# The extra pass of an overfull expert: one-hot and bias selector built ahead, panels released singly, joins replaced by waits at first use

### What is the reference?

```python
N_EXPERTS, TOP_K, D_FF_2 = 32, 4, 1024
logits = xt @ router_w + router_b                    # xt: 256 tokens x 1024
top_vals, top_idx = lax.top_k(logits, TOP_K)
gates = jax.nn.softmax(top_vals, axis=-1)
...
hcat = xblk @ w_up[e] + b_up[e]                      # for the tokens of expert e
x_glu = jnp.minimum(hcat[:, 0::2], SWIGLU_LIMIT)
x_lin = jnp.clip(hcat[:, 1::2], -SWIGLU_LIMIT, SWIGLU_LIMIT)
act = x_glu * jax.nn.sigmoid(SWIGLU_ALPHA * x_glu) * (x_lin + 1.0)
y = act @ w_down[e] + b_down[e]                      # times the gate, summed per token
```

### What does the change do?

VectorE builds the one-hot and the bias selector of a possible extra pass in every dense pass, in tiles of their own; inside an extra pass it builds the one-hot of the next. The waits of `wait_for_expert` and the join at the end go; each engine waits where it first touches what another engine made, and ahead of the next expert's first scatter tile for VectorE's end of the extra pass. The extra pass's bias matmuls move ahead of the transposes of the gathered rows, the transposes of the gated one-hot ahead of those of the activations. Each panel has a step of its own and is released by itself. Left out below are the new semaphores' names, the first count of each step semaphore, the longer iota, and the two helpers' new argument, which picks the one-hot or the selector.

```diff
--- before.py
+++ after.py
...
@@ -1381,10 +1382,10 @@
         self.gate = sb("gate_of_token", [P, TT, NE + 1])
 
         self.brow = sb("b_up", [P, 512])
-        self.brow_of = sb("b_up_selector", [P, SLOTS])
+        self.brow_of, self.brow_x = (sb(n, [P, SLOTS]) for n in ("b_up_selector", "extra_b_up_selector"))
         self.same = sb("same_mod_32", [P, NE + 1])
-        self.iota = sb("iota", [P, T])
-        self.one_hot = sb("one_hot", [P, TT, SLOTS])
+        self.iota = sb("iota", [P, T + SLOTS])
+        self.one_hot, self.one_hot_x = (sb(n, [P, TT, SLOTS]) for n in ("one_hot", "extra_one_hot"))
         self.weighted = sb("gated_one_hot", [P, TT, P])
 
         self.scatter, self.scatter_x = (sb(n, [P, T], F32R) for n in ("scatter_matrix", "extra_scatter_matrix"))
...
@@ -1455,9 +1456,9 @@
         tokens = nc.values_load(m.cnt[0:1, bass.ds(e, 1)], min_val=0, max_val=T, engines=[G.engine])
         with G.If(tokens > SLOTS):
             with G.If(tokens < 2 * SLOTS + 1):
-                for step in (3, 4, 7):
+                for step in EXTRA_PANELS:
                     G.wait_ge(*extra_step(s, "pe", e, 1, step))
-                    G.sem_inc(s.released, 2)
+                    G.sem_inc(s.released, 1)
             with G.Else():
                 G.wait_ge(*extra_step(s, "pe", e, EXTRAS, EXTRA["pe"]))
                 G.sem_inc(s.released, 6)
@@ -1498,38 +1499,32 @@
         V.scalar_tensor_tensor(x[:, tt, :], x[:, tt, :], w[:, 1, tt:tt + 1], bias, ALU.mult, ALU.add).then_inc(s.ln_done, 1)
 
 
-EXTRA = {"pe": 9, "dve": 14, "act": 6}
+EXTRA = {"pe": 12, "dve": 12, "act": 6}
+EXTRA_PANELS = (3, 4, 5, 6, 9, 10)
 EXTRAS = T // SLOTS - 1
-
-
-def wait_for_expert(E, s, e):
-
-    for event, at, share in ((s.consumed, PANELS + 6, 6), (s.gathered, 2, 1), (s.scattered, 3, 2), (s.act_T, 2, 1),
-                             (s.gated_T, 2, 1), (s.gather_copied, 2, 1), (s.act_copied, 2, 1), (s.y_copied, 2, 1),
-                             (s.y_low, 2, 1), (s.gate_summed, 2, 1), (s.scatter_made, 2, 1), (s.built, 4, 2),
-                             (s.gated, 3, 2), (s.rows_copied, 2, 1), (s.rows_T, 2, 1), (s.u_taken, 2, 1),
-                             (s.activated, 2, 1), (s.selected, 2, 1), (s.summed, 3, 2)):
-        E.wait_ge(event, at + e * share)
 
 
 def extra_step(s, engine, e, i, n):
 
     steps = EXTRA[engine]
     sem = {"pe": s.extra_pe, "dve": s.extra_dve, "act": s.extra_act}[engine]
-    return sem, (n - steps) + i * steps + e * (EXTRAS * steps)
+    return sem, (n + 1 - steps) + i * steps + e * (EXTRAS * steps)
+
+
+def extra_before(E, s, engine, e, i):
+
+    E.wait_ge(*extra_step(s, engine, e, i, 0))
 
 
 def extra_passes(E, s, e, tokens, engine, one_pass):
 
     own = extra_step(s, engine, e, 1, 1)[0]
     with E.If(tokens > SLOTS):
-        wait_for_expert(E, s, e)
         E.sem_inc(s.settled, 1)
         with E.Fori(1, EXTRAS + 1) as i:
             with E.If(tokens > i * SLOTS):
                 one_pass(i)
-                for other in EXTRA:
-                    E.wait_ge(*extra_step(s, other, e, i, EXTRA[other]))
+                E.wait_ge(*extra_step(s, engine, e, i, EXTRA[engine]))
                 E.sem_inc(s.settled, 1)
             with E.Else():
                 E.sem_inc(own, EXTRA[engine])
...
@@ -1661,6 +1656,7 @@
             gather().then_inc(s.gathered, 1)
             M.wait_ge(s.y_low, 1 + e)
             M.wait_ge(s.summed, 1 + e * 2)
+            extra_before(M, s, "dve", e, 1)
             scatter_tile(0, m.scatter, m.y).then_inc(s.scattered, 1)
             M.wait_ge(s.activated, 2 + e)
             transpose_activated().then_inc(s.act_T, 1)
@@ -1683,27 +1679,34 @@
             dve_step = lambda n: extra_step(s, "dve", e, i, n)
             act_step = lambda n: extra_step(s, "act", e, i, n)
 
-            M.wait_ge(*dve_step(2))
-            gather().then_inc(s.extra_pe, 1)
+            extra_before(M, s, "dve", e, i)
+            extra_before(M, s, "act", e, i)
+            M.wait_ge(s.built_x, 2 + e * 2)
+            M.wait_ge(s.gate_summed, 2 + e)
+            M.wait_ge(s.scatter_made, 2 + e)
+            gather(m.one_hot_x).then_inc(s.extra_pe, 1)
+            M.wait_ge(s.u_taken, 2 + e)
+            M.wait_ge(s.selected_x, 1 + e)
+            up_bias(m.brow_x)
+            M.wait_ge(s.gather_copied, 2 + e)
             M.wait_ge(*act_step(1))
             transpose_rows().then_inc(s.extra_pe, 1)
-            M.wait_ge(*dve_step(3))
             M.wait_ge(*act_step(2))
-            up_bias()
-            up_panel(m.xg_x, odd, 0)
-            up_panel(m.xg_x, odd, 1).then_inc(s.extra_pe, 1)
-            up_panel(m.xg_x, odd, 2)
-            up_panel(m.xg_x, odd, 3).then_inc(s.extra_pe, 1)
-            M.wait_ge(*dve_step(7))
+            for j in range(4):
+                up_panel(m.xg_x, odd, j).then_inc(s.extra_pe, 1)
+            M.wait_ge(*dve_step(2))
+            transpose_weighted().then_inc(s.extra_pe, 1)
+            M.wait_ge(s.act_copied, 2 + e)
+            M.wait_ge(*dve_step(8))
             transpose_activated().then_inc(s.extra_pe, 1)
+            M.wait_ge(s.y_low, 2 + e)
+            M.wait_ge(*act_step(5))
+            for j in range(2):
+                down_panel(odd, j).then_inc(s.extra_pe, 1)
+            M.wait_ge(s.summed, 3 + e * 2)
             M.wait_ge(*dve_step(10))
-            transpose_weighted().then_inc(s.extra_pe, 1)
-            M.wait_ge(*act_step(4))
-            down_panel(odd, 0)
-            down_panel(odd, 1).then_inc(s.extra_pe, 1)
-            M.wait_ge(*dve_step(12))
             scatter_tile(0, m.scatter_x, m.y_x).then_inc(s.extra_pe, 1)
-            M.wait_ge(*dve_step(13))
+            M.wait_ge(*dve_step(11))
             scatter_tile(1, m.scatter_x, m.y_x).then_inc(s.extra_pe, 1)
 
         extra_passes(M, s, e, tokens, "pe", one_pass)
@@ -1713,6 +1716,7 @@
             expert(pair * 2 + odd, odd, pair)
 
     M.wait_ge(s.y_low, 1 + NE)
+    M.wait_ge(s.extra_dve, 1 + NE * EXTRAS * EXTRA["dve"])
     for tt in range(TT):
         M.wait_ge(s.summed, 1 + 2 * NE + tt)
         scatter_tile(tt, m.scatter, m.y).then_inc(s.scattered, 1)
...
@@ -1774,18 +1778,20 @@
 
         def one_pass(i):
             pe_step = lambda n: extra_step(s, "pe", e, i, n)
+            extra_before(A, s, "pe", e, i)
+            extra_before(A, s, "dve", e, i)
             A.wait_ge(*pe_step(1))
             A.activation(m.xrows[:], m.XR, ACT.Copy).then_inc(s.extra_act, 1)
             A.wait_ge(*pe_step(2))
             A.activation(m.xg_x[:], m.xT, ACT.Copy).then_inc(s.extra_act, 1)
-            A.wait_ge(*extra_step(s, "dve", e, i, 4))
+            A.wait_ge(*extra_step(s, "dve", e, i, 6))
             A.activation(m.sig, m.glu, ACT.Sigmoid, scale=SWIGLU_ALPHA).then_inc(s.extra_act, 1)
-            A.wait_ge(*pe_step(5))
+            A.wait_ge(*pe_step(7))
+            A.activation(m.unused[:, 0:T], m.GT, ACT.Copy, accum_out=m.slot_gate_x[:]).then_inc(s.extra_act, 1)
+            A.wait_ge(*pe_step(8))
             A.activation(m.actT[:], m.at4, ACT.Copy).then_inc(s.extra_act, 1)
-            A.wait_ge(*pe_step(6))
-            A.activation(m.unused[:, 0:T], m.GT, ACT.Copy, accum_out=m.slot_gate_x[:]).then_inc(s.extra_act, 1)
-            A.wait_ge(*extra_step(s, "act", e, i, 5))
-            A.wait_ge(*pe_step(7))
+            A.wait_ge(*extra_step(s, "act", e, i, 4))
+            A.wait_ge(*pe_step(10))
             A.activation(m.y_x[0][:], m.DN, ACT.Copy, scale=m.slot_gate_x[:]).then_inc(s.extra_act, 1)
 
         extra_passes(A, s, e, tokens, "act", one_pass)
...
@@ -1905,6 +1911,10 @@
         V.wait_ge(s.sig_done, 1 + e)
         V.tensor_tensor(m.glu, m.lin, m.sig, ALU.mult).then_inc(s.activated, 1)
         select_bias(e + 1).then_inc(s.selected, 1)
+
+        for one in choose(e, m.iota[:, SLOTS:2 * SLOTS], m.one_hot_x, False):
+            one.then_inc(s.built_x, 1)
+        select_bias(e, m.brow_x).then_inc(s.selected_x, 1)
         V.wait_ge(s.scattered, 2 + e * 2)
         add_tile(0).then_inc(s.summed, 1)
         V.wait_ge(s.scattered, 3 + e * 2)
@@ -1917,30 +1927,32 @@
         def one_pass(i):
             own = lambda n: extra_step(s, "dve", e, i, n)
             pe_step = lambda n: extra_step(s, "pe", e, i, n)
-            ids = m.iota[:, bass.ds(i * SLOTS, SLOTS)]
-            for one in choose(e, ids, m.one_hot, False):
+            ids, next_ids = (m.iota[:, bass.ds(n * SLOTS, SLOTS)] for n in (i, i + 1))
+            extra_before(V, s, "pe", e, i)
+            extra_before(V, s, "act", e, i)
+            V.wait_ge(s.gated_T, 2 + e)
+            V.wait_ge(s.built_x, 2 + e * 2)
+            for one in choose(e, ids, m.weighted, True):
                 one.then_inc(s.extra_dve, 1)
             V.wait_ge(*pe_step(1))
-            select_bias(e).then_inc(s.extra_dve, 1)
-            V.wait_ge(*pe_step(4))
+            for one in choose(e, next_ids, m.one_hot_x, False):
+                one.then_inc(s.extra_dve, 1)
```

(39 more changed lines are left out.)

### Where does the old version spend its time?

One profiled execution on the slowest core, in us unless ns is written; L12 is line 12 of the kernel. 1 busy time (PEld: TensorE's weight loads), 2 busy tenths in 40 slices (PEclk: granted clock), 3 DMA queues, 4 the chain that ended last, 5 costly groups with the idle time before them and its releaser, 6 DMA issues.

```text
span 1975.8 us, 22757 instructions
## 1 busy us (share of the span) xinstructions
PE 1809.3 (92%) x8651; PEld 984.3 (50%) x8652; DVE 651.8 (33%) x856; ACT 471.1 (24%) x592; POOL 52.7 (3%) x67
## 2 busy tenths in 40 slices
PE   7989998988899999998689999999999996999996
PEld 6769994475799877554423333332332332333332
DVE  4444442342544412553322222222222222222223
ACT  1435540131444304321011111111111111111111
POOL 0000001000000020230000000000000000000000
PEclk9989998999899999998799999999999998999998
DMA  7334552411455523330599999999999995999995
GB/s 259 138 140 178 187 197 87 148 65 44 155 185 184 200 92 127 128 124 4 220 377 393 429 428 429 428 430 428 429 429 429 428 429 208 375 429 428 429 429 227
DMA packets 84954, 536.97 MB, mean 272 GB/s; under 512 B 8736, under 2 KB 8840, under 8 KB 60328
## 3 DMA queue, kind: packets, MB, share of 16 engines
q1 hardware_dynamic: 79088, 531.64, 66.5%
q10 hardware_dynamic: 5816, 4.59, 0.8%
HBM read 535.17 MB, written 1.05 MB: 271 GB/s over the span
## 4 chain that ended last, share of the span: by engine, by line
PE 68%; DMA 22%; DVE 6%; ACT 2%; issue 2%; ACTq 0%; POOL 0%; SPq 0%; PEldq 0%; DVEq 0%; POOLq 0%
DMA expert_ring<-in_expert_w_up 22%; PE psA L1569 20%; PE psB L678 9%; PE psA L689 9%; PE psB L349 6%; PE psA L362 6%; PE psB L340 6%; PE psA L1074 2%; PE psA L1575 1%; PE psB L741 1%; PE psB L1598 1%; PE psB L324 1%; PE psB L1081 1%; PE psA L1560 1%; PE psA L790 1%
## 5 line engine op out<-in xcount | busy, mean ns | idle before, releaser
L1569 PE MATMUL psA<-expert_ring,gathered_T 128*64 128x512 f32 x1024 | 455.7, 598 | 29.7 <-DMA expert_ring<-in_expert_w_up 29.7
L1570 PE MATMUL psA<-expert_ring,gathered_T 128*64 128x512 f32 x1024 | 455.7, 598 | 0.0
L1569 PEld LDWEIGHTS psA<-expert_ring,gathered_T 128*64 128x64 f32 x1024 | 135.3, 137 | 343.6 <-issue 282.7
L1569 PE MATMUL psA<-expert_ring,activated_T 128*64 128x512 f32 x528 | 241.3, 600 | 2.5 <-ACT activated_T L1784 0.3
L1570 PE MATMUL psA<-expert_ring,activated_T 128*64 128x512 f32 x528 | 241.2, 600 | 0.0
L575 DVE TENSOR_TENSOR w_low<-panel_ring,w_high 128x2048 fp32r<-128x2048 f32 x64 | 146.5, 2292 | 171.8 <-ACT w_high L621 171.8
L621 ACT ACTIVATE w_high<-panel_ring 128x2048 fp32r<-128x2048 f32 x64 | 122.4, 1915 | 179.0 <-PE psB L678 105.0
L1900 DVE TENSOR_SCALAR normed<-psA 128x512 f32<-128x512 f32 x32 | 22.1, 692 | 403.9 <-PE psA L1570 403.9
L678 PE MATMUL psB<-hT_high,w_high 128*128 128x256 f32 x512 | 145.0, 283 | 2.5 <-DVE w_low L575 2.5
L678 PE MATMUL psB<-hT_high,w_low 128*128 128x256 f32 x512 | 144.9, 283 | 0.0
L678 PE MATMUL psB<-hT_low,w_high 128*128 128x256 f32 x512 | 144.9, 283 | 0.0
(11 more groups left out here) (404 smaller groups left out, 2293.5 us busy)
## 6 DMA issues: line engine op xcount, KB each, us to landing
expert_ring<-in_expert_w_up SPq DMA_DIRECT2D x128, 2048.0 KB, 25.4
expert_ring<-in_expert_w_down SPq DMA_DIRECT2D x64, 2048.0 KB, 22.3
panel_ring<-in_mlp_w SPq DMA_DIRECT2D x32, 2048.0 KB, 8.2
panel_ring<-in_w_in SPq DMA_DIRECT2D x11, 2048.0 KB, 7.9
panel_ring<-in_fox_w_in SPq DMA_DIRECT2D x6, 2048.0 KB, 7.8
panel_ring<-in_lru_w_in SPq DMA_DIRECT2D x4, 2048.0 KB, 16.8
panel_ring<-in_lru_w_out SPq DMA_DIRECT2D x2, 2048.0 KB, 7.9
panel_ring<-in_fox_w_out SPq DMA_DIRECT2D x2, 2048.0 KB, 7.9
```

The costliest lines, as they stand in the source:

```text
L1569: M.matmul(ps[0:SLOTS], lhsT, rhs[0], **flags)
L1570: return M.matmul(ps[SLOTS:P], lhsT, rhs[1], **flags)
```

### What were the times without the change?

| what | value |
|---|---|
| three timed runs, median | 1978.04 us |
| profiled execution | 1976.96 us, its span 1975.8 us |
| TensorE (PE) busy | 1809.3 us, 92% of the span |
| VectorE (DVE) busy | 651.8 us, 33% |
| ScalarE (ACT) busy | 471.1 us, 24% |
| transfers over the span | 536.97 MB, mean 272 GB/s |
| 1500 to 1600 us, experts without an extra pass | 428 to 429 GB/s, PE busy 45 to 47 us of 50 |
| 1600 to 1650 us | 297 GB/s, PE busy 43.06 us of 50 |
| 1750 to 1850 us | 429 GB/s, PE busy 48.95 us of 50 |

### What happened to the run time?

The edit hardly moved the run time (-0.29%).

The kernel with the change took 1971.07 us, the median of 7 runs (1968.37 to 1974.08), beside 1976.5 us before (7 runs, 1975.36 to 1979.93): ratio 0.9971, 95% interval 0.9959 to 0.9982. In a second measurement, on one chip with two of the experiments, the same kernel took 1973.14 us (11 runs) against 1976.78 us, ratio 0.9975 (0.9964 to 0.9986). It is faster by 3.6 us in one measurement and 5.4 us in the other.

A forecast was written before the change was run, and what follows sets the result against it. The weight stream was taken as the limit, with TensorE's start on the next expert deciding its loss at the extra pass. Entry 2.3, bias 0.7 and exit 1.2 us sum to 4.2: 1978.0 - 4.2 = 1973.8 us, range 1970.3 to 1977.0.

The forecast's parts named there:

- entry: Start of the extra pass: TensorE's 3.29 us idle before the extra gather falls to 1.0 us, saving 2.3 us.
- bias: Inside the extra pass: 1.09 us of bias matmuls move into 0.70 us of waiting for copied rows, saving 0.7 us.
- the early transposes: Middle of the extra pass: moving the gated one-hot's transposes ahead was claimed to change nothing.
- exit: End of the extra pass: TensorE no longer waits for the last 1.22 us add, saving 1.2 us.
- the first gap of the stream: Weight transfers during the extra pass: nothing arrives from 1636 to 1656 us; claimed not to decide the stream's loss.
- The forecast restart: Weight stream after its first gap: releasing panels singly restarts it some 7 us sooner, mostly waited off at later gaps.
- the later gap: Weight stream near 1690 and 1704 us: shorter gaps where it has run ahead of the next expert's matmuls.
- The new work in every dense pass: Dense passes of all experts: the added VectorE work was claimed to fit into VectorE's idle time.

### Why was the prediction right, and where its steps were off?

**Main cause.** TensorE reaches the next expert sooner. Counted from an anchor ahead of the extra pass (the transposes of the overfull expert's activations in its dense pass), the next expert's bias matmuls start at 54.48 us before and at 48.82 us after: 5.66 us. The largest part is the entry of the extra pass: its gather starts 3.46 us sooner (12.71 us behind the anchor before, 9.25 us after). With only the join at the entry put back the kernel took 1976.76 us against 1977.21 us before, so that nearly all of the gain was lost; in its trace the gather comes 3.58 us later than after, and a lower clock behind it costs another 1.69 us. The stream of weights, which sets the end, passes on what TensorE wins: from anchor to end it is 5.39 us less, in a second profile 6.37 us.

**The sum.** The forecast was a gain of 4.2 us, from 1978.0 to 1973.8 us. Measured were 5.4 us (1976.5 to 1971.07 us) and, a second time, 3.6 us. The forecast started from three runs of the kernel before, whose median lies 1.5 us above that of seven. In the trace the terms are: entry 3.46, bias 0.82, the early transposes 0.42, exit 1.54 us, less 0.58 us in between that went to slower down and scatter matmuls; together 5.66 us. The sum was 1.5 us short of this; that 4.2 us lies between the two measured gains is partly luck.

**What decides the stream's loss: right, with one size off.** The prediction held that TensorE's lateness and not the first gap of the stream counts, and that releasing panels singly wins nothing. With the single release alone the kernel took 1978.38 us beside 1977.21 us, and with the whole change but the release 1970.08 us. The forecast restart some 7 us sooner was too much: with the single release alone it was 3.4 us, as the next transfer waits for the third panel in place of the fourth, and all of it was waited off at the later gap (1703.18 against 1703.15 us). In the kernel after, the stream restarts at 1650.38 us, or 1647.89 us on the scale of before (the anchor lies 2.49 us later), 7.7 us sooner than 1655.61 us; the rest of that is TensorE itself, whose extra up matmuls start 4.3 us sooner. At the down panels behind the later gap 4.6 us are left (1701.03 - 2.49 = 1698.54 against 1703.15 us). With the whole change but the panels released by twos, the restart comes at 1651.32 us on that scale and these down panels start at 1697.61 us, 0.9 us sooner than with the single release: the sooner restart wins nothing there either.

**Entry, 2.3 us forecast, 3.46 us measured: the mis-sized term.** The prediction kept 1.0 us of TensorE's 3.29 us idle back for the branch into the extra pass, because VectorE had a gap of 1.21 us there. TensorE has none now: the gather's first matmul starts 0.42 us after the last down matmul, as one down matmul follows another. VectorE's gap had been the joins' waits and what follows a wait, not the branch by itself: with the joins out and the one-hot built in the pass it was 0.29 us, with one wait put back at the entry 1.01 us, with all nineteen 1.71 us. An engine that waits for nothing reads the branch while its queued work still runs; one that has waited pays for the way behind the wait. This agrees with the Trainium skill, Perfetto Trace Analysis, section Sequencer Loop: an engine's instruction is pushed into a queue and waits there, while the sequencer itself runs the control instructions. The traces show both cases on TensorE: no gap after, and 1.1 us behind the event with one wait put back. Advanced Engine Details and Errata of the Trainium skill, section Engine Queue Depths, gives TensorE's queue as 64; no run here shows that figure.

**Why TensorE waited at the entry: only half told.** The prediction put TensorE's 3.29 us idle before the extra gather to the one-hot, which was built after the join. With the one-hot built ahead and the join kept the gap was 3.41 us; with the join out and the one-hot built in the pass it was 2.36 us. It takes both.

**Bias, 0.7 us forecast, 0.82 us measured.** With the bias matmuls ahead of the transposes, the way from the extra gather to the first extra up matmul fell from 5.09 to 4.27 us. With only this order undone it was 5.04 us, and the kernel took 1974.19 us against 1973.14 us, a difference not clear of noise.

**The early transposes, forecast at nothing: 0.42 us.** The transposes of the gated one-hot now run while TensorE is idle ahead of those of the activations. From the last extra up matmul to the first extra down matmul it is 5.43 us before and 5.01 us after. The down matmuls then took 7.81 instead of 7.25 us from the first start to the last, at a granted clock of 0.84 instead of 0.90, which took 0.56 us back. No run undid this order alone.

**Exit, 1.2 us forecast, about 1.5 us measured.** Without the join at the end of the extra pass, TensorE's gap before the next bias fell from 5.45 to 4.15 us, and the last scatter's matmuls took less too (from their start to the bias 6.42 us before, 4.88 us after). Before, the bias starts 4.18 us behind the end of VectorE's last add (1677.90 against 1672.50 + 1.22 us), after, 4.15 us behind TensorE's own last matmul: the wait is gone, the way behind it stays. With only the exit join back the gap was 5.63 us, and the kernel took 1974.05 us against 1973.14 us, again not clear of noise. The remaining 4.15 us are issue, time in which TensorE waited for nothing that the profile shows, and what they are was not tried. The Trainium skill, Runtime: NRT & Kernel Launch, section Instruction fetch mechanics, says that a taken branch to a target outside the fetched window stalls the engine until it is loaded; no run here shows whether these 4.15 us are that.

**The clock: left out of the sum.** The next expert's matmuls ran slower in the profile of after: its bias to the next bias took 30.30 us, before 29.24 us. The windows, before and after (PE, PEld, DVE, ACT and POOL busy, granted clock, transfers' share, GB/s), show the clock nearer to its lower level after (1.00 is 2.4 GHz, 0.50 is 1.2 GHz):

```profile
1677.80:1686.00 8.20, 8.10 (x32) 2.36 (x34) 0.77 (x3) 0.00 (x0) 0.00 (x0) 0.74 1.01 432
```

```profile
1674.70:1683.00 8.30, 8.27 (x28) 2.29 (x30) 0.93 (x4) 0.00 (x0) 0.00 (x0) 0.62 1.02 436
```

In both, TensorE had been idle for 4 to 6 us just ahead. That took back 1.06 us of the 5.66 us here; a second profile of the same kernel had 0.82 in that stretch and took 28.64 us, so this differs from execution to execution and is not shown to come from the change.

**The new work in every dense pass: right, it costs nothing.** The distance between two later experts' bias matmuls is 27.18 us before (1707.14 to 1734.32 us) and 27.17 us after, and the same with two one-hots less in each dense pass.

**Still open.** The kernel with one wait put back at the entry (1975.92 us) and the one with both the exit join and the bias order back (1975.79 us, beside 1976.04 us before) are slower in time than their traces make them from the anchor on (2.8 and 3.65 us faster than before). The time ahead of the anchor varies between executions by more than 3 us (1622.88 to 1626.17 us in the eleven profiles), which may be the reason; it was not separated. Put back alone, the exit join and the bias order cost 0.9 and 1.1 us, so it is not explained why the two together lost nearly the whole gain in time.

### What carries over to other kernels?

Where a stream and its consumer take turns at setting the pace, a gap in the stream is not a price by itself: a buffer released sooner refills sooner and then waits at the next point where the consumer is late. Look for what moves the consumer, and count the gain at the last gap. A join costs the consumer not only the slowest engine's work but also the way behind the wait (1.1 us here) and every further wait read after it (0.70 us for ten); a wait at the first use, on something that was built ahead, hides both under the work still queued.

### What did the runs show of the hardware that was not expected?

- Ten satisfied waits in a row delayed TensorE and VectorE by 0.70 us each, an estimate of 0.07 us a wait (0.70 / 10). It is the difference between all nineteen waits at the entry and the one on the low part alone, whose event comes last: ten of the others stand behind it.
- An idle gap of nearly the same length met the clock differently: after 3.29 us idle the granted clock was 1.00 from 1636.1 to 1641.2 us, after 3.41 us in the kernel with the entry join back it was 0.72 from 1638.9 to 1645.0 us, and the way from gather to up took 1.69 us longer than in the kernel after.
- Without any change to them, the first projection's 128 matmuls took 27.89 us in one profiled execution and 29.82 us in another. The loss lies at its start, where 9 matmuls stand in place of 19 from 18.2 to 22.0 us, at a granted clock of 1.00 in both. Of the eleven profiles, the four with 27.89 us reach the anchor at 1622.88 to 1623.42 us and the seven with 29.34 to 29.95 us at 1624.81 to 1626.17 us. Two profiles of one core are best compared from an anchor just ahead of the change.
